# Value sums in banks 4 and 6 and late projections in bank 7 alone, in the first half of the attention

**Profiler page.** The page is one execution under the profiler, slowest core; times in us unless marked ns, Lnnn a source line. Parts: engine busy times, 40 slices in busy tenths (PEclk is TensorE's granted clock), DMA queues, the critical chain, the costliest instruction groups (busy, mean ns, idle before and its releaser), DMA issues.

```text
span 1882.2 us, 35831 instructions; the slowest of 8 cores (1856.3 to 1882.2 us)
## 1 busy us (share of the span) xinstructions
PE 1689.3 (90%) x11208; PEld 788.8 (42%) x11208; DVE 1137.3 (60%) x1502; ACT 847.4 (45%) x1537; POOL 229.9 (12%) x477
## 2 busy tenths in 40 slices
PE   3988978878777899999999999999999999999993
PEld 1433434434454444444444444444444434444441
DVE  3864444646554557388378468558648728837735
ACT  3522214434776555255265345345435515526422
POOL 2332210000110101001001001010110100100001
PEclk9999998979887999999999999999999999999997
DMA  9688775666866465866957867776777695795551
GB/s 271 114 124 134 130 163 118 133 134 126 170 121 173 151 186 120 286 168 196 272 166 217 237 198 219 202 220 222 189 247 219 162 280 171 191 270 159 162 174 45
DMA packets 258084, 340.74 MB, mean 181 GB/s; under 512 B 111856, under 2 KB 139760, under 8 KB 256432
## 3 DMA queue, kind: packets, MB, share of 16 engines
q1 hardware_dynamic: 245712, 303.35, 56.0%
q0 software_dynamic: 11360, 33.00, 12.4%
q10 hardware_dynamic: 832, 2.10, 0.4%
HBM read 325.63 MB, written 51.77 MB: 201 GB/s over the span
## 4 chain that ended last, share of the span: by engine, by line
PE 59%; DVE 11%; issue 10%; DMA 9%; ACT 7%; SPq 3%; POOL 0%; DVEq 0%; ACTq 0%; POOLq 0%
PE ps L729 20%; PE ps L740 12%; PE ps L469 6%; PE ps L703 4%; PE ps L465 4%; DMA ring<-tape 3%; PE ps L655 3%; PE ps L558 2%; DVE cacc L1291 2%; DMA vscr<-vst 2%; PE ps L578 2%; PE ps L619 2%; ACT abuf L979 2%; DVE cacc L1294 2%; DVE gT L1311 2%
## 5 line engine op out<-in xcount | busy, mean ns | idle before, releaser
L729 PE MATMUL ps<-CC,ring 128*128 128x512 bf16 x2816 | 628.0, 380 | 20.0 <-DVE gT L1311 9.2
L729 PEld LDWEIGHTS ps<-CC,ring 128*128 128x128 bf16 x2816 | 273.8, 98 | 360.4 <-issue 36.7
L740 PE MATMUL ps<-ring,gT 128*128 128x512 bf16 x1408 | 311.6, 379 | 10.3 <-DMA ring<-tape 9.0
L989 ACT ACTIVATE cacc<-cacc 128x512 f32<-128x512 f32 x176 | 110.9, 630 | 313.0 <-DVE cacc L1294 313.0
L740 PEld LDWEIGHTS ps<-ring,gT 128*128 128x128 bf16 x1408 | 134.8, 98 | 184.6 <-issue 30.6
L1291 DVE SCALAR_TENSOR_TENSOR cacc<-abuf,cwb,cacc 128x512 f32<-128x512 f32 x176 | 131.9, 749 | 110.7 <-ACT cacc L982 110.5
L895 ACT ACTIVATE junk<-x,mvr 128x1024 bf16<-128x1024 f32 x96 | 109.5, 1141 | 196.3 <-POOL mvr L1422 196.3
L1311 DVE TENSOR_TENSOR gT<-cacc,ps 128x512 bf16<-128x512 f32 x176 | 120.5, 684 | 72.6 <-ACT cacc L989 65.0
L920 ACT ACTIVATE PT<-ps 128x1024 bf16<-128x1024 f32 (+1 forms) x124 | 122.4, 1012 | 76.8 <-PE ps L558 76.1
L979 ACT COPY abuf<-ps 128x512 f32<-128x512 f32 x176 | 101.8, 578 | 114.8 <-PE ps L729 114.8
L1237 DVE SCALAR_TENSOR_TENSOR x<-x,ps 128x1024 f32<-128x1024 f32 x32 | 37.8, 1219 | 184.9 <-PE ps L740 184.9
(11 more groups left out here) (140 smaller groups left out, 1888.0 us busy)
## 6 DMA issues: line engine op xcount, KB each, us to landing
ring<-tape SPq DMA_DIRECT2D x648, 256.0 KB, 3.9
wog<-tape SPq DMA_DIRECT2D x112, 256.0 KB, 5.8
tape<-wch POOLq DMA_DIRECT2D x84, 256.0 KB, 5.5
x<-x SPq DMA_DIRECT2D x32, 512.0 KB, 4.7
out<-x SPq DMA_DIRECT2D x32, 512.0 KB, 3.1
qkscr<-qst SPq DMA_DIRECT2D x64, 128.0 KB, 5.0
stage<-xT SPq DMA_DIRECT2D x14, 512.0 KB, 13.0
vscr<-vst SPq DMA_DIRECT2D x32, 128.0 KB, 4.4
```

The lines of the kernel that those rows point to most:

```text
L729: ins = pe.matmul(ps[:, 2 * half + f % 2, :], lhsT=ring[m % NR][:, 128 * kc:128 * (kc + 1)], rhs=CC[:, kc, 512 * w:512 * (w + 1)], start=( ...
L740: ins = pe.matmul(ps[:, down_bank(tt) + hf, :], lhsT=gT[:, f, 128 * tt:128 * (tt + 1)], rhs=ring[m % NR][:, 512 * hf:512 * (hf + 1)], star ...
```

**Starting point.**

| what | before |
|---|---|
| median time, 3 runs | 1900.24 us (1891.13 to 2014.8) |
| profiled execution, its own time | 1883.81 us |
| its span (slowest core) | 1882.2 us |
| spans of the 8 cores | 1856.3 to 1882.2 us |
| PE busy (TensorE matmul) | 1689.3 us, 90% |
| DVE busy (VectorE) | 1137.3 us, 60% |
| ACT busy (ScalarE) | 847.4 us, 45% |
| POOL busy (GpSimd) | 229.9 us, 12% |
| DMA, mean | 181 GB/s |

**Task.**

```python
h = x @ w_in[i]                        # q, k, v: 8 heads of 64; u, z: 8 groups of 64
q = _partial_rope(q, positions)        # the first 16 of 64 dimensions are rotated
k = _partial_rope(k, positions)
# for (window, dilation) in ((128, 1), (512, 4), (2048, 16)), causal, query t sees t, t-d, ..., t-window:
out = sum(exp(scores) * v) / sum(exp(scores))      # the three merged by their denominators
mix = concat(attention, gmlp) @ w_o
x = LN1(alpha*x + mix)                 # then the feed-forward, LN2, the gated embedding, LN3
```

**Change tried.** Value sums of the first half go to banks 4 and 6 in turn, window by window, as they did already for windows 16 to 27, and the wait of a window's first sum is for the window two before it. The reciprocal and the multiplication of these windows come one step later in the order of ScalarE and VectorE (`single` is false for them). Late projections after the first five use bank 7 alone, each waits for the eviction of the one before, they are dealt out at 0.66 a step, and VectorE evicts each in the step after the one in which it is made.

```diff
     for q in range(NHALF):
-        share += 1.25 if q in WIN else 0.5
+        share += 0.66
         LQ[q] = min(len(LATE), int(share))
...
+    def late_bank(n):
+
+        return 6 + n % 2 if n < FILL else 7
+
     def num_bank(win):
 
-        return 4 if win < 16 or win >= 28 or win % 2 == 0 else 6
+        return 4 if win >= 28 or win % 2 == 0 else 6
 
     def single(q):
 
-        return q in WIN and (WIN[q] < 16 or WIN[q] >= 28)
+        return q in WIN and WIN[q] >= 28
...
         def late(n):
             if n >= 2:
-                pe.wait_ge(s_ev2, n - 1)
-            accumulate(LATE[n], 6 + n % 2).then_inc(s_pj2, 1)
+                pe.wait_ge(s_ev2, n - 1 if n < FILL else n)
+            accumulate(LATE[n], late_bank(n)).then_inc(s_pj2, 1)
...
-                if 0 < win <= 16 or win >= 29:
+                if win >= 29:
                     pe.wait_ge(s_norm, win)
-                elif win >= 18:
+                elif win >= 2:
                     pe.wait_ge(s_norm, win - 1)
                 pe.wait_ge(s_mk, q)
...
-                bank = 6 + LPLACE[("rope", t8, j)] % 2
+                bank = 7
                 dve.wait_ge(s_pj2, LPLACE[("rope", t8, j)] + 1)
...
-            bank = 6 + n % 2
+            bank = late_bank(n)
...
-            while 0 < q <= NHALF + 1 and out_of < max(LQ.get(q - 1, 0) - 1, LQ.get(q - 2, 0)):
+            while 0 < q <= NHALF + 1 and out_of < LQ.get(q - 1, 0):
                 late(out_of)
                 out_of += 1
```

**Outcome.** Change in run time: +0.55%.

| what | before | after |
|---|---|---|
| median time of 21 runs each | 1886.14 us | 1898.38 us |
| ratio | 1 | 1.0055, 95% interval [1.0032, 1.0079] |
| profiled execution | 1883.81 us | 1900.36 us |
| ahead of the first half, mean of 8 cores | 282.3 us | 286.1 us |
| first half of the attention, mean of 8 cores | 194.6 us | 202.4 us |

A forecast was written before the change was run, and what follows sets the result against it. TensorE was taken to bound the kernel, 90% of its span. 9.6 us of division waits removed, less 2 for rotary evictions and 2 for the earlier stall, gave some 5 to 6 us: 1891 us, range 1878 to 1906.

The forecast's parts named there:

- takes 0.69 us and fits between two projections: Late projections in bank 7: each waits for the eviction before it; an ordinary eviction, 0.69 us, fits between two projections.
- 9.6 us of waits for the division: Window starts, first value sum into bank 4: of 23.0 us in nine waits, all but one of 13.4 us can go.
- perhaps 2 us more: Rotary pairs in adjacent steps, three times, hold bank 7 for three operations: 2.4 us of waits before, perhaps 2 more after.
- the long wait behind the rotary tables: Seventh block's tables: rotary evictions come one or two steps sooner, tables no sooner, so the stall opens about 2 us earlier.
- The strongest way to the other side: One bank: evictions waiting for qst stores or tables stop TensorE in four blocks, 5 us each less 9.6: about 1904 us.
- rotary evictions are the ones to watch: Late projections: a rotary eviction holds the bank for three operations, unlike an ordinary one; perhaps 2 us more of waits.

The follow-up runs named there:

- the two parts of the order alone: The kernel before with only the even dealing and the earlier eviction, banks 6 and 7 and value sums in bank 4 as they were: ratio 1.0138 [1.0101, 1.0176].

**Why the prediction was wrong.**

I had forecast 5 to 6 us less and a time of 1891 us; it was 1898.38. Against the kernel before, 1886.14 us, it became some 10 us more, 0.55% [0.32, 0.79].

The main cause is the place of the late evictions in VectorE's order, one step earlier than before. In a kernel that has bank 7 for the late projections and value sums in banks 4 and 6 in turn (the alternation), this move by itself takes the ratio to the kernel before from 1.0006 [0.9976, 1.0036] to 1.0078 [1.0043, 1.0114]; the even dealing by itself takes it to 1.0034 [0.9999, 1.0068], which can't be told from nothing. And the other way round, bank 7 and the alternation without the two leave the time as it was, while earlier eviction and even dealing alone, with value sums in bank 4 and late projections in banks 6 and 7 as they were, make it 1.38% longer [1.01, 1.76].

How it works: VectorE takes its list in order. An eviction that comes a step earlier more often finds its projection still being made: over the first half VectorE stood 35.6 us for projections in the kernel before and 80.8 us with the two parts of the order alone (means of 8 cores). While it stands, the mask and the division that TensorE needs next stand behind the eviction, although their own inputs are ready. In the changed kernel the value sums wait 7.4 us for masks in four places, 2.44 us in one of them, just after a rotary eviction; with the eviction put back these waits are under 0.1 us (mean of 8 cores). The Trainium skill's page "PSUM — Partial Sum Buffer" (section "Engine vs sequencer instructions") calls the queue of VectorE "strict FIFO"; the trace agrees, the mask that was wanted, with its input ready at 369.05 us, started at 377.49, after the last operation of the rotary eviction that began at 376.88.

The steps of the prediction, one by one:

- *The step that failed: that an ordinary eviction "takes 0.69 us and fits between two projections", and that only the bank and the tables have to be counted.* I costed the eviction by its length and the bank it holds, and its move in VectorE's order only by 2 us at the long wait for the tables. I gave no cost to what then stands behind it, though a rotary eviction is four operations, each as long as a copy or longer. That term was missing from the sum, and it is the largest: of the 16 us between the forecast and the outcome it is some 9, an estimate from 1.0055 less 1.0006 of 1886 us, and the other 7 are bank 7 and the alternation, which were to gain 5 to 6 and gained nothing.
- *That 9.6 us of waits for the division can be taken away.* All went, but the term was too small: the rows that I read ended at 460 us, before the last three windows. Over the whole first half the waits were 28.5 us in 12, which is 15.1 without the long one of 13.4, in which VectorE stood for the rotary tables. With earlier eviction and even dealing put into the kernel before they are 30.6 us (mean of 8 cores) with no long one among them, about twice that, and the alternation is worth 1.5% where the new order is in (1.0207 without it, 1.0055 with it). So it paid back most of what the order took.
- *That rotary evictions in one bank cost "perhaps 2 us more".* Too low. Without the long wait for the tables, TensorE waited 8.5 us for rotary evictions (20.1 less 11.6) where it had been 2.4, and 9.4 us for value and plain ones (5.3 + 2.8 + 1.3), where it had been nothing: 15.5 us of new waits, as much as the alternation had removed. Bank 7 alone cost 0.34% [0.01, 0.66].
- *That the long wait behind the rotary tables opens earlier and costs 2 us more.* It did not grow for TensorE: 11.6 us instead of 13.4, of which the tables took VectorE 11.97 us instead of 13.41. That it did not go either is, by the code, because SyncE loads the tables behind a wait for window 7, which the change left where it was.
- *The strongest way to the other side*, that evictions which wait for stores stop TensorE at once in all four blocks, named the one bank and not the order. With the one bank and the alternation alone the time stayed the same. It put the loss at 20 less 9.6 us, which is the size that came, by luck and not by this mechanism (on the some 1896 us from which the forecast starts that gives 1906 us, not 1904).
- *That rotary evictions are the ones to watch* held: with the rotation of the late queries and keys left out in both kernels, the ratio was 0.9988 [0.9948, 1.0027] for the kernel before and 0.9957 [0.9927, 0.9987] for the changed one, so that no cost of the change is seen then.

What stays open: the four kernels with bank 7 and the alternation, whose dealing and eviction are each as before or as changed, lie within 0.7% of each other with intervals of 0.2 to 0.4% to either side, so how large each part is within them is known only roughly. Taken out of the changed kernel, the earlier eviction gave back 0.21%, which is not clear of noise, and whether the even dealing costs 0 or 0.5% isn't known. Nor is the 1.38% all the eviction's: no kernel has the earlier eviction with the old banks and the old dealing. In the kernel with even dealing and earlier eviction alone, on one core, six of the 12 waits for the division have an eviction and a mask ahead of the division (14.2 us, 8.3 in the kernel before), and three have no projection left by the even dealing to fill the time of the division (7.4 us, 1.9 in the kernel before). With the value sums in two banks there are no waits for the division at all.

**What to carry to other kernels.**

When an operation is moved ahead on an engine that works its list in order, look at what now stands behind it, and at when its own input is made: an eviction that reaches the front of the list before its matmul has ended holds up everything behind it that was ready. And when work is spread evenly, look at what it was covering: here a projection at the end of each window had filled the time of the division, and where it was gone a wait of 0.6 us became 2.45. A wait that is removed on the busiest engine is a gain only if the next wait isn't already there; here 15 us of waits for one bank were taken away and as many for another bank were made. And take the rows of a stretch from its first to its last instruction; a window that ended 21 us early lost a third of the term here.

**What the runs showed of the hardware.**

In these traces waits cost more than their own length, as TensorE's granted clock is lower during and after them. The windows view of the kernel before, six microseconds a row, around the long stall:

```profile
394.00:400.00 6.00, 5.52 (x48) 2.47 (x46) 0.46 (x1) 2.97 (x5) 0.49 (x1) 1.00 0.79 117
400.00:406.00 6.00, 0.00 (x0) 0.00 (x0) 0.00 (x0) 0.78 (x1) 0.00 (x0) 0.65 0.68 120
406.00:412.00 6.00, 0.00 (x0) 0.00 (x0) 3.83 (x6) 0.00 (x0) 0.00 (x0) 0.50 0.42 128
412.00:418.00 6.00, 4.97 (x55) 2.81 (x56) 4.66 (x7) 1.02 (x1) 0.49 (x1) 0.50 0.63 187
418.00:424.00 6.00, 6.00 (x65) 2.81 (x64) 1.75 (x3) 3.16 (x4) 0.00 (x0) 0.93 0.78 80
```

The granted clock goes from 1.00 (2.4 GHz) to 0.50 (1.2 GHz) while TensorE stands still, and is still 0.50 from 412 to 418 us, when it works again. The Trainium skill's page "TensorE: Matmul & The Clock Gate" (Part 1, "What's actually happening") names two states, 2.4 GHz when busy and 1.2 GHz when idle; the rows agree with both levels.

Over the whole first half (means of 8 cores) it adds up, for the same matmuls. Waits are TensorE's:

| kernel | waits, us | TensorE busy, us | granted clock |
|---|---|---|---|
| before | 37.2 | 157.3 | 0.919 |
| the change | 41.7 | 160.0 | 0.917 |
| even dealing and earlier eviction alone | 51.6 | 165.2 | 0.893 |
| the change without the alternation | 59.7 | 168.8 | 0.887 |

In the third line the first half became 22 us longer, of which the waits are 14.3 us (51.6 - 37.2) and slower matmuls 7.9 (165.2 - 157.3). Between the first two lines the clock is the same; a few matmul records missing from a trace can make the 2.7 us of busy time there.
